# Square norm tiles two steps ahead, and copy transposed units ahead of raw ones, in the first stage of a hybrid decoder layer

**Profile.** One profiled execution on the slowest core, in us unless ns is written; L12 is line 12 of the kernel. 1 busy time (PEld: TensorE's weight loads), 2 busy tenths in 40 slices (PEclk: granted clock), 3 DMA queues, 4 the chain that ended last, 5 costly groups with the idle time before them and its releaser, 6 DMA issues.

```text
span 1369.3 us, 17709 instructions; the slowest of 8 cores (1353.2 to 1369.3 us)
## 1 busy us (share of the span) xinstructions
PE 1071.2 (78%) x5819; PEld 503.7 (37%) x5927; DVE 720.7 (53%) x736; ACT 546.9 (40%) x758; POOL 275.5 (20%) x345
## 2 busy tenths in 40 slices
PE   1565777778797888875799689999989992299995
PEld 1222343334343433332344344444444441144442
DVE  3244657587887878751899324444444452022222
ACT  3333578366665655633132243444433441011111
POOL 4100101143443443400656200000000000000000
PEclk9977799799999999997899899999999997599998
DMA  9420300200110111055798321212222213632332
GB/s 213 114 63 0 62 3 2 39 16 9 23 21 5 24 24 16 9 131 195 243 305 288 97 41 31 39 32 35 36 31 33 38 16 77 128 93 93 111 105 81
DMA packets 35728, 100.06 MB, mean 73 GB/s; under 512 B 5528, under 2 KB 7560, under 8 KB 34712
## 3 DMA queue, kind: packets, MB, share of 16 engines
q1 hardware_dynamic: 22248, 67.95, 15.3%
q0 software_dynamic: 13392, 30.97, 13.9%
HBM read 103.39 MB, written 26.92 MB: 95 GB/s over the span
## 4 chain that ended last, share of the span: by engine, by line
PE 50%; DMA 12%; DVE 12%; issue 11%; ACT 9%; POOL 3%; SPq 1%; ACTq 1%; DVEq 0%; POOLq 0%
PE p5ub L858 3%; PE p5ua L858 3%; PE p5gb L858 3%; PE p5uc L858 3%; PE p5gd L858 3%; PE p5ud L858 3%; PE p5ga L858 3%; PE p5gc L858 3%; DMA wd<-w_down_t 3%; DMA p6xb<-x_d 2%; PE p4bc L1186 2%; ACT L1284 2%; PE p4ba L1186 2%; PE PJb L908 2%; PE PJc L908 2%
## 5 line engine op out<-in xcount | busy, mean ns | idle before, releaser
L1627 DVE SCALAR_TENSOR_TENSOR p5acca<-p5rawa,c_cwf,p5acca 128x2048 f32<-128x2048 f32 x22 | 51.7, 2351 | 114.5 <-ACT p5acca L1284 113.3
L1627 DVE SCALAR_TENSOR_TENSOR p5accb<-p5rawb,c_cwf,p5accb 128x2048 f32<-128x2048 f32 x22 | 51.7, 2351 | 83.1 <-ACT p5accb L1284 82.0
L1277 PE MATMUL p6ba<-wd,hff 128*128 128x512 bf16 (+1 forms) x194 | 45.6, 390 | 46.0 <-DMA wd<-w_down_t 44.3
L1284 ACT ACTIVATE p6ja<-p6ya 128x1024 bf16<-128x1024 f32 (+1 forms) x9 | 9.5, 1057 | 124.6 <-DVE p6ya L1624 124.6
L1284 ACT ACT_TABLE_LOAD x37 | 47.5, 1283 | 15.6 <-DMA p1xa<-xp 5.7
L752 POOL TENSOR_TENSOR xdd<-x_tok,dec_all 128x1024 bf16<-128x1024 bf16 x16 | 35.5, 2221 | 71.6 <-DVE x_tok L1621 71.6
L739 POOL TENSOR_TENSOR tD<-x_tok,c_d 128x1024 bf16<-128x1024 bf16 x16 | 30.4, 1902 | 84.2 <-PE Y L1085 81.8
L1627 DVE SCALAR_TENSOR_TENSOR acca<-u,c_cws,acca 128x512 f32<-128x512 f32 x32 | 45.5, 1422 | 3.0 <-ACT acca L1284 1.0
L1277 PEld LDWEIGHTS p6ba<-wd,hff 128*128 128x128 bf16 (+1 forms) x198 | 19.5, 99 | 70.9 <-issue 49.2
L1627 DVE SCALAR_TENSOR_TENSOR accb<-u,c_cws,accb 128x512 f32<-128x512 f32 x32 | 43.8, 1367 | 2.7 <-ACT accb L1284 1.0
L1277 PE MATMUL p6bb<-wd,hff 128*128 128x512 bf16 (+1 forms) x194 | 44.0, 379 | 0.2
(11 more groups left out here) (705 smaller groups left out, 2629.4 us busy)
## 6 DMA issues: line engine op xcount, KB each, us to landing
wd<-w_down_t POOLq DMA_DIRECT2D x5, 1024.0 KB, 24.2
ssm_s<-oba SPq DMA_DIRECT2D x8, 512.0 KB, 5.4
ssm_s<-obb SPq DMA_DIRECT2D x8, 512.0 KB, 4.4
y_p<-p6oa SPq DMA_DIRECT2D x8, 512.0 KB, 2.8
y_p<-p6ob SPq DMA_DIRECT2D x8, 512.0 KB, 2.8
p4xa<-xp SPq DMA_DIRECT2D x6, 512.0 KB, 5.2
x_d<-p4ya SPq DMA_DIRECT2D x6, 512.0 KB, 3.4
p6xa<-x_d SPq DMA_DIRECT2D x6, 512.0 KB, 4.3
```

The source lines that it names most:

```text
L1277: last = e.matmul(bank[0:n, :], lhsT=b.hff[:, k, c0:c0 + n], rhs=b.wd[:, k, hf * 512:(hf + 1) * 512], start=(k == 0), stop=(k == NFT - 1))
L1284: e.activation(out=out, in_=in_, func=func, **kw).then_inc(sem, 1)
L1627: e.scalar_tensor_tensor(out=out, in0=in0, scalar=scalar, in1=in1, op0=ALU.mult, op1=op1).then_inc(sem, 1)
```

**Timings so far.**

| | us |
|---|---|
| median of 3 runs | 1371.79 (1365.8 to 1435.4) |
| profiled execution, its time | 1370.48 |
| profiled execution, its span (core 2, the slowest) | 1369.3 |
| spans of the eight cores | 1353.2 to 1369.3 |
| TensorE busy | 1071.2, 78% |
| VectorE busy | 720.7, 53% |
| ScalarE busy | 546.9, 40% |
| GpSimd busy | 275.5, 20% |

**Task.**

```
u    = rms_norm(x, norm_mix_w)                       # d_model 1024
proj = u @ w_in
z, xbc, dt_raw, g_b, g_c, h = split(proj)            # 1024, 1536, 16, 1024, 1024, 1024
xbc  = silu(causal_dwconv(xbc, 4 taps) + bias)       # -> xs 1024, B 2x128, C 2x128
dt   = softplus(dt_raw + dt_bias)
y    = ssd_scan(xs, dt, a, B, C) + d * xs            # 16 heads of 64, chunks of 128
y    = group_norm(y * silu(z))
sc   = g_b * causal_dwconv(g_c * h, 3 taps)
x    = x + concat(y, sc) @ w_out
x    = x + conv_ffn(rms_norm(x))                     # d_ff 2816, 3 taps, silu gate
out  = rms_norm(x)
```

**Change tried.** ScalarE's order alone is changed. Nine squares, no longer eight, come ahead of its loop over k; the square in step k is that of tile 9+k (k under 8), where it was that of tile 8+k (k under 9). In each step the copy of the transposed unit k-4 stands ahead of the raw copy of unit k. The waits of each instruction are those that it had. The loads of weight tiles keep their place among GpSimd's first eight roots.

```
-    for i in range(8):
+    for i in range(9):
         square1(i)
...
             samples()
+        if k >= 4:
+            unit_tokens(k - 4)
         if k < 24:
             raw_unit(k)
-        if k >= 4:
-            unit_tokens(k - 4)
+        if k < 8:
+            square1(9 + k)
         if 15 <= k < 18:
             new_rows(k - 15)
-        if k < 9:
-            square1(8 + k)
         if k < 24:
             first_tap_unit(k)
```

**Estimate beforehand.** The prediction took a chain of waits, with no engine full, to bound the kernel. 1370.48 - 62.4 (a) - 4.5 (b) gave 1303.6 us for the profiled execution; with the median 1.3 above, 1305 us, range 1292 to 1331.

**After the run.** New time over old: 0.9522, so faster.

The changed kernel took 1303.36 us (median of 4 runs, 1302.16 to 1306.73) against 1369.47 for the kernel before: a ratio of 0.9522, 95% interval 0.9503 to 0.9541. The forecast was 1305 us, range 1292 to 1331, "faster". The profiled execution took 1302.16 us, 68.3 less than that of before, where the sum had 66.9.

A forecast was written before the change was run, and what follows sets the result against it.

The forecast's parts named there:

- the sum: Whole profiled execution: 1370.48 less 62.4 for (a) and 4.5 for (b), giving 1303.6 us.
- The bound of before: 43 to 153 us: no engine full; a chain of waits through square, root and norm sets nine steps of 12.06 us.
- (a): Squares one step earlier: VectorE bounds steps at 5.85 us; with (b)'s share in steps 4 to 11, saves 62.4 us.
- 1.7 us in hand: Nine steps: norm 9+k ready at S+4.1, VectorE asks at S+5.85, S being the start of its step k.
- The clock: TensorE's granted clock taken as full in the new steps, at least 0.95 from 45 to 115 us.
- The second rival: Nine steps: clock stays at its lower level, 1326 to 1331 us; mixed clock 1313; chance 0.14 (1313 to 1331).
- (b) behind unit 12: Token copies ahead of raw copies shorten TensorE's waits and VectorE's holes: 4.5 us, between 0 and 8.
- The third rival: Nine steps: norm chain stays late and only the token copies count, 12 to 17 us; 1355 us, chance 0.05.
- The fourth: Slower rival: ScalarE, in order, is held at a square by a tile's load; about 1400 us, chance 0.03.
- (b) could cost nothing: Raw copy behind token copy: the transposes it waits for are done 3.6 us before raw copy k can begin.

The follow-up runs named there:

- lighter_vector_step: Changed kernel with the last tap of units 0 to 8 left out but for one column: 1302.2 us, ratio 0.9518.
- squares_only: Changed kernel with the token copies back behind the raw copies, so only the squares are moved: 1317.79 us.
- silu_ahead_of_first_tap: Changed kernel with silu k-2 ahead of first tap k from step 8 on: ratio 0.9539.
- tokens_only: Kernel before with the token copies ahead of the raw copies, squares in their old place: 1358.83 us.

**Why the prediction was right, and where a step missed.**

**The bound of before**: shown. Squares moved alone take 50.0 us out; the token copies alone leave a wait of 5.26 us for the norm tile.

**(a), the nine steps**: shown, on core 2 nearly to the microsecond. Forecast for core 2: unit 9 from 151.8 to 93.7, unit 12 from 178.1 to 115.7. Core 2 of the changed kernel has 93.1 and 115.3. The median core moved by 60.5 us at unit 12, 1.9 less than the 62.4 of the sum, since core 2 was the slowest of before and stood 1.8 us behind the median there. The VectorE step is 5.77 and not 5.85, since instructions overlap by 0.09. TensorE's wait in it is 1.2 to 1.3 us, forecast 1.1. That VectorE is the bound was tested by making it lighter. The "1.7 us in hand" of the square's loop was too much, though, since it was worked out with 2.37 us from the square to the norm. In the changed kernel GpSimd's root takes longer there as well:

```profile
78.64 1.05 ACT L1284 ACTIVATE p1na<-p1xd 128x1024 bf16<-128x1024 f32 x1
...
80.36 1.60 POOL L683 TENSOR_TENSOR p1rb<-p1rb,mhalf 128x1 f32<-128x1 f32 x1
```

The step began at 77.09 and the root ends at 81.96, so with the 0.1 us from there to a norm the next one could begin at S+5.0 and not at S+4.1; VectorE asks for it at S+5.8. That is 0.8 us in hand. The loop spans two steps, so it is 0.4 a step, and lighter_vector_step gained 0.46 before the loop bound.

**The clock**: full from 45 to 115 us on core 4 as forecast. The worst core (7) in the 52 us from 43 to 95 has 0.93: its units 1 and 4 took 5.30 us, behind waits of 2.95 and 1.97 us. Such dips fell between 45 and 75 us on five of the eight cores, and from 75 to 115 us all eight had 1.00. The second rival did not come. By the rule of the Trainium skill named in the prediction (TensorE: Matmul & The Clock Gate, "A second HAM failure mode: psum-queue depth-cycling") the clock would have swung; with waits of 1.3 us between groups, round the same three PSUM pairs, it did not. With waits of 2.4 us (squares_only) it was granted 0.77 from 95 to 110 us on four cores of eight (0, 3, 5 and 6), and core 4 had lower stretches there and from 60 to 75 us, so the margin is not wide.

**(b) behind unit 12**: the step that missed, in size: "then VectorE is full to the end of the stage. I take 4.5". The median core took 67.1 us from unit 12 to the second stage before, 64.3 after: 2.8. The row of 149.70 has still 2.13 us of the hole, and then each unit takes 4.27 us. I had left out that a token copy between the raw copy and the first tap had also covered the time until the raw copy's result can be read; with nothing between, the first tap waits 0.26 us, ScalarE needs 4.27 us a unit and is the bound in VectorE's place. The five units from 153.97 to 175.55 take 21.6 us, where at VectorE's 3.97 they would take 19.9: these 1.7 us are what is missing from the 4.5. silu_ahead_of_first_tap, where that gap is covered and the pitch is 3.97, shows it: there the median core takes 62.8 us from unit 12 to the second stage, 4.3 less than before, near the 4.5 that I had taken.

**The sum**: 1.4 us off for the profiled execution, and that is in part luck. The stage gave 63.1 on the median core (forecast 66.9), and between the two slowest cores 63.3, from 245.16 to 181.91; the other 5 us of the profiled pair lie behind it, where the change does nothing, within the spread that the cores have there in every kernel. They made up for the 3.6 that the stage fell short.

**The third rival** (the norm chain stays late) did not come: the norms came at VectorE's pitch from the third step on. **The fourth**, ScalarE held by a load, came once and small: square 9 waited 1.79 us on core 4, since tile 9 landed at 45.3, and norm 9 came at 47.66 for a forecast of 46.6. After that no square waited. **(b) could cost nothing** by its waits on the transposes; what it did cost is the gap above.

**What to carry to other kernels.**

When nothing is full and the same chain repeats, price the chain by hand from its rows: take out the late link, then look for the next loop (an engine's step, a buffer given back, a load four tiles back) and take the longest. Count for each engine the wait that a moved instruction used to cover: an instruction put out from between a writer and its reader on the same engine uncovers their gap in every round. Shorter waits of TensorE pay twice, as its clock stays up, and that share can be measured by filler matmuls that leave the waits alone, in those steps in which the filler does hold the clock up. Take a duration from a row in which the other engines do what they will do after the change: the root's 0.89 us had been read next to an idle VectorE.

**What the runs showed of the hardware.**

- On ScalarE an activation that reads what the one just ahead of it wrote starts 1.27 us after it (168.67 to 169.94); one that reads something else starts 0.92 us after a raw copy. The difference is paid once a unit where nothing stands between the two.
- Idle time that comes in pieces of 1.3 us in a step of 5.8 left the clock at 2.4 GHz from 75 us on, on all eight cores. With pieces of 2.4 us in 6.9 it stayed there on core 6 from 60 to 95 us and was 0.77 from 95 to 110; from 75 us through unit 9 only three cores of eight kept it. Waits near 5 us in 11 to 12 (tokens_only) gave means of 0.79 to 0.81.
- GpSimd's two small instructions of a root took 0.89 us together while VectorE was idle (from 75.63 on core 5 of squares_only), and 1.85 and 1.96 while it ran its taps (72.06 to 73.91 in lighter_vector_step, 80.00 to 81.96 in the changed kernel). The cause was not tested.
- A norm tile of 512 KB landed in 12 to 13 us while the weight tiles were loaded, and in 3.4 alone; this was the only place where the earlier squares met a late load.
